# Sliding-window attention inside a hybrid layer: another order of the steps of a visit

### What does this kernel compute?

```python
def swa_sink_mixer(q, k, v, q_gain, k_gain, sinks):      # 8 heads of 64, 2 key/value heads, window 128
    ...
    scores = jnp.einsum('bnqhgd,bnkhd->bnhgqk', qb, kb)
    ...
    scores = jnp.where(mask[None, :, None, None], scores, NEG_INF)
    s = sinks.astype(f32).reshape(ATTN_KV_HEADS, ATTN_GROUP)[None, None, :, :, None, None]
    m = jnp.maximum(jnp.max(scores, axis=-1, keepdims=True), s)
    p = jnp.exp(scores - m)
    denom = jnp.sum(p, axis=-1, keepdims=True) + jnp.exp(s - m)
    out = jnp.einsum('bnhgqk,bnkhd->bnqhgd', p / denom, vb)
    return out.reshape(B, S, ATTN_WIDTH)

def reference(x, ...):
    ...
    proj = u @ w_in[l]
    ...
    o_rec = hgrn2_mixer(hq, hf, hi, hg, lb_all[l], hgrn_out_gain[l])
    o_att = swa_sink_mixer(aq, ak, av, q_norm_gain[l], k_norm_gain[l], attn_sinks[l])
    mixed = jnp.concatenate([o_rec, o_att], axis=-1).astype(h.dtype)
    h = h + mixed @ w_out[l]
    u = rms_norm(h, norm2_gain[l])
    h = h + (jax.nn.silu(u @ w_ffn_gate[l]) * (u @ w_ffn_up[l])) @ w_ffn_down[l]
```

### What was edited?

The steps inside a visit stand in another order; transposes, their evacuations and value products of a unit come one visit earlier; there is one visit fewer, and the dense parts are dealt out anew (17 in both lists). What each step does is the same.

```diff
-LAG = 3
-VISIT_PARTS = (1, 2, 2, 2, 2, 2, 1, 1, 2, 2)
+LAG = 2
+VISIT_PARTS = (1, 2, 2, 2, 2, 2, 2, 2, 2)
...
     for i in range(0, units + 2 * LAG, 2):
-        visits.append([s for s in (("SN", i - 2), ("TR", i - 4), ("AE", i - 5), ("TR", i - 3), ("SN", i - 1),
-                                   ("PV", i - 6), ("PV", i - 5), ("SC", i), ("SC", i + 1), ("SE", i), ("SE", i + 1))
+        visits.append([s for s in (("SN", i - 2), ("SN", i - 1), ("SC", i), ("SC", i + 1), ("SE", i), ("PV", i - 4),
+                                   ("PV", i - 3), ("AE", i - 3), ("TR", i - 2), ("SE", i + 1), ("TR", i - 1))
                        if 0 <= s[1] < units])
```

### What does the profiler show before the change?

One profiled execution on the slowest core, in us unless ns is written; L12 is line 12 of the kernel. 1 busy time (PEld: TensorE's weight loads), 2 busy tenths in 40 slices (PEclk: granted clock), 3 DMA queues, 4 the chain that ended last, 5 costly groups with the idle time before them and its releaser, 6 DMA issues.

```text
span 1080.0 us, 16139 instructions
## 1 busy us (share of the span) xinstructions
PE 1071.3 (99%) x6322; PEld 882.8 (82%) x6322; DVE 667.0 (62%) x818; ACT 508.1 (47%) x807; POOL 371.4 (34%) x333
## 2 busy tenths in 40 slices
PE   9999999999999999999999999999999999999998
PEld 9998877777878787877888888888888877888886
DVE  7305588669698957994433424343332688788776
ACT  8414467666567534563333333333333554545431
POOL 0301143100000007207544453644545743434362
PEclk9999999999999999999999999999999999999999
DMA  8101100110124043114313232331322775454433
GB/s 293 40 1 46 53 20 21 39 42 21 40 76 155 16 147 118 40 39 159 134 58 127 108 122 64 127 127 47 139 108 101 261 294 175 127 168 152 132 102 157
DMA packets 37530, 113.26 MB, mean 105 GB/s; under 512 B 4944, under 2 KB 9808, under 8 KB 36048
## 3 DMA queue, kind: packets, MB, share of 16 engines
q1 hardware_dynamic: 37024, 111.90, 30.2%
q10 hardware_dynamic: 432, 0.33, 0.1%
HBM read 83.64 MB, written 28.57 MB: 104 GB/s over the span
## 4 chain that ended last, share of the span: by engine, by line
PE 88%; DVE 5%; issue 2%; POOL 2%; DMA 1%; ACT 1%; SPq 0%; DVEq 0%; POOLq 0%; ACTq 0%
PE ps L1378 27%; PE ps L1380 26%; PE ps L1379 26%; PE ps L1602 1%; PE ps L1575 1%; DMA araw<-wd 1%; PE ps L1619 1%; PE ps L1617 1%; DVE h L1798 1%; PE ps L1559 1%; PE ps L1622 1%; DVE olo L1803 1%; PE ps L1628 1%; PE ps L1545 0%; PE ps L1417 0%
## 5 line engine op out<-in xcount | busy, mean ns | idle before, releaser
L1759 DVE TENSOR_TENSOR glo<-graw,ghi 128x1024 fp32r<-128x1024 f32 x21 | 27.2, 1294 | 141.1 <-POOL s34raw L710 140.9
L1378 PE MATMUL ps<-uhi,whi 128*128 128x512 f32 x272 | 111.5, 410 | 0.0
L1379 PE MATMUL ps<-ulo,whi 128*128 128x512 f32 x272 | 106.1, 390 | 0.0
L1380 PE MATMUL ps<-uhi,wlo 128*128 128x512 f32 x272 | 106.1, 390 | 0.0
L2146 DVE TENSOR_TENSOR yacc<-ps,yacc 128x512 f32<-128x512 f32 x104 | 68.6, 683 | 10.6 <-PE ps L1380 10.5
L1378 PE MATMUL ps<-ubhi,arhi 128*128 128x512 f32 x176 | 69.2, 393 | 0.8 <-DVE arlo L2121 0.5
L1380 PE MATMUL ps<-ubhi,arlo 128*128 128x512 f32 x176 | 68.5, 389 | 0.0
L1379 PE MATMUL ps<-ublo,arhi 128*128 128x512 f32 x176 | 68.5, 389 | 0.0
L1378 PE MATMUL ps<-u2hi,ghi 128*128 128x512 f32 x168 | 65.5, 390 | 1.6 <-DVE glo L1759 1.6
L1378 PE MATMUL ps<-ohi,s34hi 128*128 128x512 f32 x168 | 65.4, 389 | 0.8 <-ACT ps L1203 0.8
L1378 PE MATMUL ps<-ohi,s12hi 128*128 128x512 f32 x168 | 65.6, 390 | 0.2 <-DVE olo L1803 0.2
(11 more groups left out here) (339 smaller groups left out, 2912.7 us busy)
## 6 DMA issues: line engine op xcount, KB each, us to landing
hidden<-hst SPq DMA_DIRECT2D x11, 1792.0 KB, 6.0
ubraw<-hidden SPq DMA_DIRECT2D x33, 512.0 KB, 5.5
graw<-wg SPq DMA_DIRECT2D x22, 512.0 KB, 4.3
uraw<-wu SPq DMA_DIRECT2D x21, 512.0 KB, 3.5
wraw<-wproj SPq DMA_DIRECT2D x17, 512.0 KB, 3.5
araw<-wd SPq DMA_DIRECT2D x22, 384.0 KB, 4.7
h<-xT SPq DMA_DIRECT2D x8, 512.0 KB, 4.8
h_kept<-h SPq DMA_DIRECT2D x16, 256.0 KB, 2.2
```

Of the source, the lines that this page charges most:

```text
L1378: nc.tensor.matmul(out, whi_, xhi_, start=first, stop=False, skip_group_check=seeded)
L1379: nc.tensor.matmul(out, whi_, xlo_, start=False, stop=False, skip_group_check=seeded)
L1380: return nc.tensor.matmul(out, wlo_, xhi_, start=False, stop=last, skip_group_check=seeded)
L1759: nc.vector.tensor_tensor(glo[g % 2][:, :], graw[g % 2][:, :], ghi[g % 2][:, :].bitcast(F32), ALU.subtract).then_inc(s_glo, 1)
```

### How long did it take before?

| what | before |
|---|---|
| median of three runs | 1083.67 us (1082.54 to 1084.31) |
| the profiled execution's own time | 1081.77 us |
| its span in the profile | 1080.0 us |
| PE busy | 1071.3 us (99%) |
| DVE busy | 667.0 us (62%) |
| ACT busy | 508.1 us (47%) |
| POOL busy | 371.4 us (34%) |
| PE's share of the chain that ended last | 88% |

### What was expected?

TensorE was taken to bound the attention stretch; 2.0 us of stalls less 0.3 us for the dropped visit boundary gave +1.5 to +2 us. The forecast was 1085.1 us, range 1082.9 to 1088.0 us.

### Did it help?

New time over old: 1.0034, so close to no change.

With the change the kernel took 1086.40 us (median of 8 runs, 1086.02 to 1087.53) where it had taken 1082.62 us (median of 8 runs of the same time, 1081.87 to 1084.31). The ratio is 1.0034, 95% interval 1.0025 to 1.0043: slower by 3.8 us.

What follows compares the result with a forecast made beforehand.

Steps and rivals of the forecast that it cites:

- one visit boundary: In TensorE's attention stretch: one change into and out of dense work is dropped, saving about 0.3 us.
- A ring of 7.2 to 7.3 us: VectorE masks two units, evacuates; ScalarE copies, takes exponentials; VectorE takes the reciprocal: 7.2 to 7.3 us, as long as TensorE's visit.
- Two waits for GpSimd in the first visits with transposes: At the attention's front, TensorE waits for GpSimd's second scaling (1.04 us each), about 0.7 us in each of two visits.
- The first weight split on VectorE: Placed before transpose 2 (1.23 us), now in the ring: some 0.6 us of waiting before the next visit's second value product.
- In all 2.0 us of stalls: TensorE's waits in the attention summed: +2.0 us, less 0.3 us saved, giving +1.5 to +2 us.
- Later stages shift by as much or absorb a little: Stages behind the attention get the same work in the same order, so they move by the attention's loss or slightly less.
- The strongest way to the other side: About a microsecond of slack between scores and transposes hides the stalls; only the missing boundary counts: 1083.3 us, not slower.
- The likeliest case, within 0.2%: Whole kernel's time within 0.2% of before: chance 0.54, against 0.38 for slower and 0.08 for faster by over 0.2%.

### Why was the prediction right on the mechanism and short on the size?

The main cause of the 3.8 us: in the new order ScalarE takes the second unit's exponentials only behind its copy of the first unit's transpose, and that copy waits for VectorE. This closes a ring over VectorE and ScalarE of 7.38 us a visit (the steps of two units) against 7.33 us of TensorE's work in a visit, so lag is carried through the whole attention, and GpSimd's 1.04 us scalings now lie uncovered between reciprocals and transposes at the pipeline's two ends. With the exponentials moved ahead of that copy alone, the attention's stretch on TensorE fell from 63.11 to 61.12 us and the time from 1.0034 to 1.0018 of before; with GpSimd's scaling also cut to a quarter of its columns (the rest left unscaled, to test) it was 59.64 us against 59.56 us before, and the time 1.0001 of before. The shortened scaling without the reordered exponentials gave nothing (1.0039). So about 2.0 us of the stretch's 3.55 us go with the ring, and the other 1.5 us are waits for GpSimd that can be won only once the ring is open.

- *TensorE bounds the stretch, and what can be saved is one visit boundary, a change into and out of dense work, about 0.3 us.* Right. No wait was named for TensorE before; 0.2 to 0.3 us came back.
- *A ring of 7.2 to 7.3 us closes, as long as TensorE's visit; a lag is hardly won back.* Right: 7.38 us from one masking of two units to the next, and opening the ring alone made VectorE wait 0.95 us for TensorE instead of 1.59 us for ScalarE.
- *Two waits for GpSimd in the first visits with transposes, 0.7 us each.* Right: 0.53 and 0.85 us. They did not add to the loss by themselves, though: with short scaling on the changed kernel TensorE merely arrived earlier at ScalarE's copy.
- *The first weight split on VectorE, now inside the ring, costs 0.6 us in the next visit.* Right in place; 0.36 us.
- *In all 2.0 us of stalls.* Here it failed: 3.8 us. The sum took the lag as a matter of the front only. It left out the second weight split, 1.22 us on VectorE ahead of two reciprocals, behind which TensorE lost 1.06 us, and the drain: the last visit with transposes has no scores ahead of its value products, so TensorE meets ScalarE's copy 1.6 us earlier, and lost 0.95 us. The ring as long as the visit, which the prediction itself states, means that the lag is still there at the end; the term for collecting it was missing.
- *Later stages shift by as much or absorb a little.* They shifted: the recurrence's first ladder products start 3.64 us later, at 222.05 us instead of 218.41 us.
- *The strongest way to the other side, stalls hidden by about a microsecond of slack.* It did not come: TensorE stood still from the first visit with transposes on.
- *1085.1 us, 0.13% above before, range 1082.9 to 1088.0 us.* The range held the 1086.4 us, but it is wide for a change of this size, and part of the nearness is luck: the forecast was a rise of 1.4 us from 1083.67 us, the median of the three runs known then, and the rise measured was 3.8 us from 1082.62 us. The likeliest case, within 0.2%, was not the one that came.

The Trainium skill, on its page "PSUM — Partial Sum Buffer", section "Engine vs sequencer instructions", says that the queues of ScalarE, VectorE and GpSimd are strict FIFO. The trace agrees: ScalarE sat idle for 0.56 us ahead of a copy that was not ready, while a unit whose row maximum was done stood next in its list. The Trainium skill, on its page "Perfetto Trace Analysis", section "Identifying the Most-Contended Engine", calls TensorE's busy share a poor measure of how close a kernel is to its roofline, because pipelined instructions look smaller in the trace. No run here measures that closeness, but the busy time misleads here as well: it rose by 1.0 us, from 1071.3 to 1072.3 us, while 3.55 us were lost, and only the starts of the matmuls show where.

### What carries over to other kernels?

When a pipelined step is moved one visit sooner, follow each in-order engine's list, over the waits that link it to the others, round to where it meets itself, and compare that ring with the visit of the engine that bounds: here a ring of 7.38 us against 7.33 us held every lag until the drain collected it. The engine that a wait names may be only the last link; shorten it alone and the time may move to the next link, so test the suspected pace and the last link singly and together. Filler work moved to cover a wait is missing where it came from, and can reorder an evacuation ahead of the next stage's chain: with one dense part moved ahead of the last visit, 0.96 us were covered and a wait of 2.7 us opened.

### What did the runs show that was not expected?

GpSimd's scaling did not fall in proportion: 1.04 us for 512 elements a partition, 0.40 us for 128. A quarter of the columns leaves 39% of the time. A straight line through these two points, an estimate, gives about 1.66 ns an element and 0.19 us that stay; its copy of 4 elements also took 0.19 us.
